# Hybrid decoder layer on eight cores: order of the first loads, of stores against casting loads, and of small steps within a tile

## The edit

The first tile's x is loaded by GpSimd ahead of `w_ada`, no more by SyncE. In the loop, GpSimd issues the casts of the `up` pieces first, then the stores of the tile before, then the next casts, then x and the x copy (`xc_`) for later tiles. SyncE issues the second gate's store and reload behind the first three down pieces and the four output-projection pieces that stand between them, and the transposes of the norms one or two pieces later. TensorE's `up_(t, 4)` moves ahead of the first scores, `up_(t, 9)` ahead of the second pool step; VectorE's order of `relu_`, `diffs`, `ev_tok` and `pool_` changes with it; on ScalarE the second `Sbf_` of a step moves up, and three squares move behind `osq_`.

```diff
-        x0_l = [landing("l_x0%d" % i) for i in range(4)]
...
@@ tensor_program
                 tok_(n, "v", 3)
+                up_(t, 4)
                 scores(n, 0)
                 key_tr(n, 0)
-                up_(t, 4)
...
                 pool_(n, 0)
+                up_(t, 9)
                 pool_(n, 1)
-                up_(t, 9)
                 pool_(n, 2)
@@ scalar_program
                 for j in range(3):
                     m = 13 + 7 * j
                     Sbf_(n, 4 * j)
+                    Sbf_(n, 4 * j + 1)
                     sq_(t, m)
-                    Sbf_(n, 4 * j + 1)
+                    Sbf_(n, 4 * j + 2)
                     sq_(t, m + 1)
-                    Sbf_(n, 4 * j + 2)
-                    sq_(t, m + 2)
                     Sbf_(n, 4 * j + 3)
-                    sq_(t, m + 3)
                     osq_(n, j)
-                    sq_(t, m + 4)
+                    sq_(t, m + 2, m + 3, m + 4)
                     rs_(n, j)
@@ vector_program
                 decays(n, 2)
+                diffs(n, 3)
+                ev_tok(n, "p", 1)
                 relu_(t, 5)
-                ev_tok(n, "p", 1)
                 mask_(n, 2)
-                diffs(n, 3)
+                decays(n, 3)
                 relu_(t, 6)
-                decays(n, 3)
                 ev_tok(n, "p", 3)
...
                 pool_(n, 0)
+                relu_(t, 9)
                 pool_(n, 1)
-                relu_(t, 9)
@@ pool_program
             e.memset(epsc[:], EPS).then_inc(eps_p.mark("eps"), 1)
+            for j in range(4):
+                x_(0, j)
             small("idn", V(cbt, 0, [[1, 128]]), cb_d.ap()[:, 0:128])
             for hb in range(4):
                 ada_(hb)
...
             for t in range(NT):
                 lo = number["wup", t, 0] + 1
                 hi = number["wup", t + 1, 0] + 1 if t + 1 < NT else len(pieces)
-                mid = number["wdn", t, 6]
-                casts(lo, mid)
+                early = number["wup", t, 8]
+                mid = number["wdn", t, 0]
+                casts(lo, early)
+                if t > 0:
+                    for j in range(4):
+                        store_(t - 1, j)
+                casts(early, mid)
+                if 1 < t + 1 < NT:
+                    for j in range(4):
+                        x_(t + 1, j)
                 if t + 2 < NT:
                     for j in range(4):
                         xc_(t + 2, j)
                 casts(mid, hi)
-                if t < NT - 1:
-                    for j in range(4):
-                        store_(t, j)
-                if t + 2 < NT:
-                    for j in range(4):
-                        x_(t + 2, j)
@@ sync_program
             small("cT", cT[:], cT_d.ap())
-            for j in range(4):
-                e.dma_start(out=row(xh, j, D), in_=x_d.ap()[j * 128:j * 128 + 128, :]).then_inc(x_land(0, j).mark(0), 16)
...
                 if t == 0:
-                    loads(at("wup", t, 8), at("wdn", t, 0))
+                    loads(at("wup", t, 8), at("wdn", t, 3))
                     gate_keep(1)
-                    loads(at("wdn", t, 0), at("wdn", t, 9))
+                    loads(at("wdn", t, 3), at("wdn", t, 9))
                 else:
                     loads(at("wup", t, 8), at("wdn", t, 9))
-                loads(at("wdn", t, 9), at("wdn", t, 12))
+                loads(at("wdn", t, 9), at("wdn", t, 13))
                 tr_norm(2, n)
-                loads(at("wdn", t, 12), at("wdn", t, 14))
+                loads(at("wdn", t, 13), at("wdn", t, 15) + 1)
                 if n + 1 < NT:
                     tr_norm(1, n + 1)
-                hi = at("wup", n, 0) + 1
-                loads(at("wdn", t, 14), hi)
+                loads(at("wdn", t, 15) + 1, at("wup", n, 0) + 1)
```

More of the change, by code:

```diff
@@ L277, in w_land @@
             return (wc_l if casted(pieces[n]) else wr_l)[place[n]]
-        def x_land(t, j):
-            return x_l[slots(t)[j]] if t > 0 else x0_l[j]
         release = {}
@@ L787, in sumsq @@
                     else:
-                        w.wait_ge(x_land(t, j), x_land(t, j)[t])
+                        w.wait_ge(x_l[s], x_l[s][t])
                     if t > 0:
@@ L1329, in x_ @@
                     w.wait_ge(o_l[s], o_l[s][t - 2])
-                e.dma_start(out=row(xh, s, D), in_=x_d.ap()[r0:r0 + 128, :]).then_inc(x_land(t, j).mark(t), 16)
+                e.dma_start(out=row(xh, s, D), in_=x_d.ap()[r0:r0 + 128, :]).then_inc(x_l[s].mark(t), 16)
             def xc_(t, j):
```

## The program it belongs to

```python
mod = silu(c) @ w_ada + b_ada                      # shift, scale, gate for two sub-layers
u = rmsnorm(h, norm_mix_w) * (1 + sc_a) + sh_a
q, f_logit, v, g, p = split(u @ w_in, [512, 1024, 1536, 2048])      # 1024 -> 2560
o_rec = hgrn2(q, f_logit, v, g)       # 4 heads, state 128x128, chunks of 32 tokens:
#   S_c = decay_c * S_(c-1) + k_out^T v ;  o = tril(q~ k~^T) v + q_in S ; o = rmsnorm(o) * w * silu(g)
o_pool = pool_mixer(p)                # trailing means of 2/4/8/16 tokens minus the token, linear map
h = h + gt_a * (concat(o_rec, o_pool) @ w_out)
u = rmsnorm(h, norm_mlp_w) * (1 + sc_m) + sh_m
h = h + gt_m * (relu(u @ w_up) ** 2 @ w_down)      # 1024 -> 4096 -> 1024
out = rmsnorm(h, norm_final_w)
# x: (32, 2048, 1024) float32
```

## The kernel as it stood

| | |
|---|---|
| time, median of 3 runs | 2953.27 us (lowest 2952.51) |
| profiled execution | 2957.11 us, its span 2955.5 us |
| spans of the cores | 2943.5 to 2955.5 us |
| TensorE busy | 2747.3 us, 93% of the span |
| VectorE, ScalarE, GpSimd busy | 59%, 45%, 5% |
| mean DMA rate | 189 GB/s |
| TensorE busy, 0 to 50, 50 to 100, 100 to 150, 150 to 200 us | 1.99, 32.02, 24.59, 30.07 us |
| TensorE busy, 800 to 1600 us | 790.00 us of 800 |
| mean granted TensorE clock of the slowest core | 0.977 |

### One profiled run, no edit

The page is one execution under the profiler, slowest core; times in us unless marked ns, Lnnn a source line. Parts: engine busy times, 40 slices in busy tenths (PEclk is TensorE's granted clock), DMA queues, the critical chain, the costliest instruction groups (busy, mean ns, idle before and its releaser), DMA issues.

```text
span 2955.5 us, 48338 instructions; the slowest of 8 cores (2943.5 to 2955.5 us)
## 1 busy us (share of the span) xinstructions
PE 2747.3 (93%) x16568; PEld 1374.9 (47%) x16568; DVE 1740.0 (59%) x3394; ACT 1330.5 (45%) x2312; POOL 158.8 (5%) x303
## 2 busy tenths in 40 slices
PE   1669879979999999999999999999999999999998
PEld 0335335434454545445454544545454544545443
DVE  0557437546475756657576665757566665757632
ACT  1545336344453644445264544536354443526321
POOL 1011111100000000000000000000000000000000
PEclk9869899989999999999999999999999999999999
DMA  8779778967775757576684757666575757656553
GB/s 157 120 157 187 155 202 172 212 188 192 228 228 160 226 173 224 166 223 198 176 243 135 221 183 219 200 184 230 148 230 180 223 182 205 209 166 220 155 173 107
DMA packets 267534, 558.35 MB, mean 189 GB/s; under 512 B 140304, under 2 KB 140432, under 8 KB 266016
## 3 DMA queue, kind: packets, MB, share of 16 engines
q1 hardware_dynamic: 224384, 394.71, 43.8%
q0 software_dynamic: 42912, 160.55, 23.6%
HBM read 534.80 MB, written 57.70 MB: 200 GB/s over the span
## 4 chain that ended last, share of the span: by engine, by line
PE 79%; DVE 8%; DMA 5%; issue 4%; ACT 3%; SPq 0%; DVEq 0%; ACTq 0%; POOL 0%; POOLq 0%
PE pb L342 33%; PE pb L535 28%; PE pb L508 8%; PE pb L386 5%; DVE S L1063 4%; DVE pb L986 2%; DMA rsb<-wpool 2%; DMA wsl<-w_in 1%; PE pb L467 1%; DMA wsl<-wout_s 1%; PE pb L463 1%; ACT Sbf L760 1%; PE pb L475 1%; DMA wsl<-w_up 1%; PE pb L434 1%
## 5 line engine op out<-in xcount | busy, mean ns | idle before, releaser
L342 PE MATMUL pb<-u2T,wsl 128*128 128x512 bf16 x4096 | 935.7, 380 | 34.4 <-DMA wsl<-w_up 31.7
L535 PE MATMUL pb<-wsl,hidT 128*128 128x512 bf16 x4096 | 895.4, 379 | 3.2 <-DVE gbc L982 1.4
L535 PEld LDWEIGHTS pb<-wsl,hidT 128*128 128x128 bf16 x4096 | 396.3, 98 | 479.6 <-issue 9.3
L342 PEld LDWEIGHTS pb<-u2T,wsl 128*128 128x128 bf16 x4096 | 387.8, 98 | 471.7 <-issue 43.1
L777 ACT ACTIVATE hidT<-pb 128x512 bf16<-128x512 f32 x512 | 305.1, 596 | 550.9 <-DVE pb L986 550.0
L986 DVE TENSOR_SCALAR pb<-pb 128x512 f32<-128x512 f32 x512 | 348.9, 696 | 246.5 <-PE pb L342 246.5
L982 DVE TENSOR_TENSOR pb<-pb,gbc 128x512 f32<-128x512 f32 x256 | 177.3, 698 | 370.3 <-PE pb L535 308.4
L342 PE MATMUL pb<-ucT,wsl 128*128 128x512 bf16 x1536 | 345.4, 384 | 8.7 <-ACT ucT L826 4.0
L1063 DVE SCALAR_TENSOR_TENSOR S<-S,decs,pb 128x128 f32<-128x128 f32 x1024 | 286.4, 343 | 23.8 <-DVE S L1063 17.3
L342 PEld LDWEIGHTS pb<-ucT,wsl 128*128 128x128 bf16 x1536 | 151.6, 99 | 195.5 <-issue 18.7
L508 PE MATMUL pb<-wsl,ucT 128*128 128x512 bf16 x1024 | 230.4, 386 | 11.4 <-DMA wsl<-wout_s 11.4
(11 more groups left out here) (120 smaller groups left out, 2086.2 us busy)
## 6 DMA issues: line engine op xcount, KB each, us to landing
wsl<-wup_s SPq DMA_DIRECT2D x216, 512.0 KB, 7.3
wsl<-wdn_s SPq DMA_DIRECT2D x216, 512.0 KB, 4.5
wsl<-win_s SPq DMA_DIRECT2D x140, 512.0 KB, 5.7
xh<-x POOLq DMA_DIRECT2D x60, 512.0 KB, 7.3
wsl<-wout_s SPq DMA_DIRECT2D x60, 512.0 KB, 3.6
out<-xh POOLq DMA_DIRECT2D x60, 512.0 KB, 6.8
wsl<-w_up POOLq DMA_DIRECT2D x40, 512.0 KB, 12.3
wsl<-w_down POOLq DMA_DIRECT2D x40, 512.0 KB, 10.1
```

The costliest lines, as they stand in the source:

```text
L342: i = e.matmul(pb[bank][:], lhsT=W8(n, k, off, 128), rhs=row(srcT, k), start=k == 0, stop=k == 7)
L535: i = e.matmul(pb[j][:], lhsT=V(hidT, k * TT + j * 128, [[1, 128]]), rhs=W4(n, k % 4), start=k == 0, stop=k == 31)
```

## A guess before measuring

TensorE was taken to bound the kernel, so only the start, first tile borders and short repeated waits could win: 17 + 29 + 9 + 15 = 70 us, 2953 - 70 = 2883 us, range 2855 to 2905.

## On the chip

Run time went down by 2.3%.

The changed kernel takes 2881.24, 2884.76 and 2885.50 us against 2952.51 and 2953.27 us before: the ratio is 0.9766, 95% interval [0.9738, 0.9794], some 69 us less.

A forecast was written before the change was run, and what follows sets the result against it.

The forecast's parts named there:

- the borders: Ends of the first tiles, GpSimd's queue: casts put first remove TensorE's w_up waits of 15.0 and 16.7 us; 29 of 31.7 counted.
- The start: Start of the kernel: wpool, with x moved to GpSimd's queue, lands about 25 us sooner; 17 us counted.
- its lower bound: Whole kernel: 2855 us if the start gains its full 25 us and the clock stays up for want of stalls.
- The gate row: The wout_s loads, now ahead of the second gate's store and reload: 9 us counted of TensorE's 11.4 us wait.
- The steady tiles: Steady tiles: up 4 ahead of scores covers ktil's 9.0 us, earlier Sbf and osq shorten 7.5 and 6.5; 15 of 23.0 counted.
- The strongest way to slower: State steps in the loop: rs behind three squares on ScalarE makes 45 steps wait about 2 us each, 90 us; 2973 us.

## Looking back

### Why the prediction was right or wrong

The kernel gained some 69 us because four groups of waits were cut, none of which is the whole story. Each part of the change, taken back alone, puts the end of tile 14 later by: the order on the three compute engines 28.4 us, the first tile's x 19.7 us, GpSimd's loop 18.2 us, SyncE's loop 13.3 us. Together 79.6 us, where the whole change won 75.3 us at that point (the profiled executions are 72.4 us apart); the parts overlap by a few us, or that is the scatter of single executions. The largest cause is thus the order inside a tile, small waits that come in every tile, and of it the early Sbf and osq on ScalarE alone were worth 17.3 us.

The forecast of 2883 us fits the measured 2881.24, 2884.76 and 2885.50 us, but its sum does so by luck: errors that cancel. One step failed, the borders, of which the first paid nothing and the two together 18.2 us where 29 were counted; the other three terms were set too low (19.7 us for 17, 13.3 for 9, 28.4 for 15).

**The start, 17 us said.** VectorE's first work, and so the first norm, stood behind small loads that stood behind 2 MB of x in SyncE's queue. With x moved the first state step starts at 107.9 instead of 127.6 us, and with only that undone it starts at 127.3 us. The mechanism was right. The load of wpool came sooner by more than the estimated 25 us, 16.6 instead of 48.1 us to land, and then the loads of w_ada became the limit: TensorE's wait for them grew from 24.1 to 31.5 us. Median times from issue to landing, 0 to 130 us, in the changed kernel:

```profile
rsb<-wpool SPq DMA_DIRECT2D x1, 256.0 KB, 16.6
...
psc_t<-psc SPq DMA_DIRECT2D x1, 2.0 KB, 10.1
```

The Trainium skill, DMA: Bandwidth & Descriptors, Queues, rings and completion order, says that a DMA engine takes the queues that have work in turn, a packet at a time. The two traces agree: SyncE's small loads landed up to 34 us sooner (psc from 44.3 to 10.1 us) when the 2 MB ahead of them in their own queue went, though GpSimd's queue then held the same 2 MB more.

**The borders, 29 of 31.7 us said: this is the step that failed.** GpSimd's queue waited at the end of a tile for the final rows and their store, and the casts for the next tile waited behind it; that wait came at the start of tile 1 and of tile 2. The forecast took both waits, 15.0 and 16.7 us, as time won. At tile 2 the removal paid more than its wait: with GpSimd's loop alone put back the tile took 20.8 us more. There the kernel of before waited 16.7 us for w_up and 3.4 us for win_s, and then TensorE began again at the lower of its two levels, 1.2 instead of 2.4 GHz, for some microseconds. The kernel before, by stretch (us; busy us and instructions of TensorE, its weight loads, VectorE, ScalarE, GpSimd; granted clock; DMA share; GB/s):

```profile
628.00:636.00 8.00, 4.00 (x10) 1.20 (x11) 0.94 (x2) 2.86 (x4) 0.00 (x0) 0.50 0.72 206
636.00:644.00 8.00, 8.00 (x28) 3.15 (x27) 4.49 (x6) 3.10 (x5) 0.53 (x1) 0.70 0.96 292
644.00:652.00 8.00, 8.00 (x55) 5.17 (x54) 4.08 (x8) 6.84 (x13) 0.53 (x1) 1.00 0.63 122
```

On core 7 tile 2 fell from 198.5 to 175.6 us: 18.0 us less idle and 4.9 us less busy time of TensorE. The forecast's sum had nothing for the second; it named the clock only for its lower bound.

At tile 1 its removal paid nothing that stands clear of the scatter: the tile took 191.2 us before and takes 191.7 us now (190.4 and 190.9 us on core 7). The 15 us for w_up are gone, but 5.1 us for w_down and 7.1 us for wout_s are new, and the 3.0 us of idle time that are left as a gain went on the clock. Before, one stall stood there, and behind it TensorE ran for some microseconds at the lower level (first row); now it does so behind the wait for w_down and again behind those for wout_s (second and third row), and its busy time in the tile grew from 173.6 to 177.1 us:

```profile
436.00:444.00 8.00, 7.60 (x29) 3.19 (x30) 1.42 (x2) 3.31 (x5) 0.27 (x1) 0.79 0.62 179
476.00:484.00 8.00, 5.38 (x13) 1.90 (x14) 1.44 (x2) 0.11 (x1) 0.00 (x0) 0.57 1.02 184
500.00:508.00 8.00, 5.08 (x13) 1.59 (x12) 1.88 (x3) 0.38 (x1) 0.00 (x0) 0.51 0.77 183
```

The forecast priced the wait and did not follow the moved transfers to their new place. In the kernel of before the four loads of x were issued from 423.2 to 427.2 us, ahead of the w_up casts at 427.7 us, while TensorE stood still until 436.4 us. The change issues x for the next tile and the x copy for the one after, 4 MB, just ahead of the first w_down casts, in a tile in which 16 down and 15 up pieces are cast. GpSimd's DMA issues in that stretch (start us, us, what, idle before):

```profile
443.06 2.11 POOL L1324 DMA_DIRECT2D xh<-x  x4
445.13 1.08 POOL L1330 DMA_DIRECT2D fg<-x  x2
446.17 1.09 POOL L1330 DMA_DIRECT2D qs<-x  x2
447.21 0.58 POOL L1361 DMA_DIRECT2D wsl<-w_down  x1
```

A w_down cast issued at 454.49 us then lands after 30.75 us, where the median of such casts in that tile was 13.9 us; SyncE's queue can load wout_s only behind the copies of the first down pieces to scratch, which wait for those casts to land:

```profile
478.44 7.18 SPq L1421 DMA_DIRECT2D wdn_s<-wsl  x2
485.71 2.96 SPq L1432 DMA_DIRECT2D wsl<-wout_s  x4
```

That the bytes do it was shown: with these eight loads cut to 64 of 1024 columns, and nothing reordered, both waits go, the clock stays at its upper level and tile 1 takes 180.1 us. With the copies to scratch put behind the loads of wout_s instead, and no byte saved, the wait for wout_s goes, but that for w_down grows from 5.1 to 11.3 us, and tile 1 takes 186.4 us. So the queue's order has a share, 5.3 us, and the bytes the larger, 11.6 us; the two overlap. The Trainium skill, DMA: Bandwidth & Descriptors, Issuing engines are not separate DMA queues, says that transfers issued by different engines run on the same DMA engines and interleave. The trace agrees: with the loads that SyncE issues put sooner, the first w_down cast, which GpSimd issues, took 37.32 us to land instead of 31.2 us.

**The gate row, 9 us said.** The loads of wout_s in tile 0 stood behind the store and reload of the second gate. The mechanism was right: put back, the wait in tile 0 is 11.8 us, as it was 11.4 us before; without it 3.2 us are left. That makes 10.8 us by the end of tile 0, and 13.3 us by the end of tile 14.

**The steady tiles, 15 of 23.0 us said.** The three waits of TensorE, behind 600 us, were those ahead of the first scores, which need ktil (9.0 us), for Sbf (7.5 us) and for osq (6.5 us). All three went, each with its own edit, and the tiles from 3 to 14 take 22.1 us less by these orders; in the tiles ahead of them the same orders were worth 6.3 us more. The discount was right and the term still too small. Other waits did take the place of some, 2.1 us ahead of the third scores and 6.8 us ahead of the state steps, and TensorE's idle time in tiles 3 to 14 fell by 14.9 us, from 24.0 to 9.1 us. But its busy time for the same matmuls fell too, from 2005.2 to 1997.0 us. With ScalarE's order alone put back it is 2005.3 us again, so it belongs to that order; why is not shown. That the later transposes cost nothing held: with them put back the tiles from 3 on kept their 167.3 to 167.8 us.

**The strongest way to slower did not come.** It was that rs, the scale of the normalised head output, now behind three squares on ScalarE, would hold up every state step. Behind 600 us the state steps wait 6.8 us in all, in 38 waits of 0.2 us at most that no engine ends, against the 90 us of that case.

### What to carry to other kernels

When TensorE is 99% busy in the steady part, waits of under a microsecond that come in every tile can together be worth more than stalls of 15 us that come once: 28.4 us here, against 18.2 us for two such stalls, for reordering a few small operations so that each engine works in the order in which the others deliver. When a blocking wait is taken out of a DMA queue, ask where its transfers run now: what ran under the stall has to run beside the casts, and where the DMA engines are nearly full (a busy share of 0.89 in tile 1 here) the stall only changes its name. Price a stall of TensorE with the matmuls behind it at the lower clock; in tile 1 of the changed kernel waits of 12.2 us cost 17.5 us on core 7, as the run with narrow loads shows. Put small loads that start the program ahead of any large one in their own queue.

### What the runs showed of the hardware

A 2 KB load took 44.3 us to land with 2 MB ahead of it in its queue and 10.1 us without, while another queue was full in both cases. Behind the stall of before at the start of tile 2 the granted clock was 0.50 and then, over 8 us of unbroken work, 0.70; TensorE's busy time in that tile was 4.9 us above that of the changed kernel, whose clock there was 1.00. Waits of only 5.1 us for w_down and 7.1 us for wout_s did the same in tile 1: the granted clock was 0.57 and 0.51 in the 8 us around the restarts, and TensorE's busy time 5.7 us above that of the run in which both waits were gone. With 4 MB of x ahead of it in GpSimd's queue the first w_down cast (512 KB) took 31.2 us to land, where the median of such casts in that tile was 13.9 us.
